# Remainders of the w_up panels: from VectorE to GpSimd, in one kernel of two transformer blocks

### What does this kernel compute?

```python
def swiglu(h, w_up, w_down):
    a, b = jnp.split(h @ w_up, 2, axis=-1)
    return (jax.nn.silu(a) * b) @ w_down

# first block
h2 = modulate(rmsnorm(x, g_ffn[l]), mod[:, 3, None], mod[:, 4, None])
x = x + mod[:, 5, None] * swiglu(h2, w_up[l], w_down[l])      # w_up: 1024 x 5632, w_down: 2816 x 1024
...
# second block: modulation from c, a matrix-vector product with mod_w (1024 x 6144 for each layer)
```

### What does the change do?

The function that forms the remainder of a `w_up` panel is taken off VectorE, where it stood in the residual ahead of the feed-forward part (panels 0 and 1) and in each pair of panels. GpSimd forms the same 22 remainders in the same order, two halves each, ahead of its other work. VectorE keeps the modulation panels, the evictions, the remainders of the activations and those of `w_down`.

```diff
-            def lo_up(p):
-
-                for j in range(2):
-                    half = slice(j * D, (j + 1) * D)
-                    dve.wait_ge(sems["up_hi"], 2 * p + j + 1)
-                    ins = TT(wd_split[:, p % 2, 1, half], slot(UP[p])[:, half], wd_split[:, p % 2, 0, half].bitcast(f32), SUB)
-                ins.then_inc(sems["up_lo"], 1)
-
-            residual("proj", 16, (1, 3), {5: lambda: lo_up(0), 6: lambda: lo_up(1)})
+            residual("proj", 16, (1, 3))
...
                 mod_between(1, 16)
-                if n + 1 < FT // 2:
-                    lo_up(2 * n + 2)
-                else:
+                if n + 1 == FT // 2:
                     lo_down(0)
...
                 if n >= 2:
                     hf_lo(n - 2)
-                if n + 1 < FT // 2:
-                    lo_up(2 * n + 3)
-                else:
+                if n + 1 == FT // 2:
                     lo_down(1)
...
             pool.dma_start(subT, a["subT"][0]).then_inc(sems["sub_in"], 16)
 
+            for p in range(FT):
+                for j in range(2):
+                    half = slice(j * D, (j + 1) * D)
+                    pool.wait_ge(sems["up_hi"], 2 * p + j + 1)
+                    ins = pool.tensor_tensor(wd_split[:, p % 2, 1, half], slot(UP[p])[:, half],
+                                             wd_split[:, p % 2, 0, half].bitcast(f32), SUB)
+                ins.then_inc(sems["up_lo"], 1)
             pool.wait_ge(sems["modulated"], 1)
```

### What did one profiled run look like?

The page is one execution under the profiler, slowest core; times in us unless marked ns, Lnnn a source line. Parts: engine busy times, 40 slices in busy tenths (PEclk is TensorE's granted clock), DMA queues, the critical chain, the costliest instruction groups (busy, mean ns, idle before and its releaser), DMA issues.

```text
span 2612.0 us, 43051 instructions
## 1 busy us (share of the span) xinstructions
PE 2536.4 (97%) x15972; PEld 2268.9 (87%) x15972; DVE 1767.5 (68%) x3535; ACT 1239.3 (47%) x2429; POOL 79.4 (3%) x42
## 2 busy tenths in 40 slices
PE   8999999999999999999999998999999999999997
PEld 4587889988889999999888887679999999888886
DVE  3672668865359977786788874538986777555554
ACT  2322124342244467775444443333547776555554
POOL 0000000000050000000000000014000000000000
PEclk9999999999999999999999999689999999999998
DMA  6562567656334544344777754122554344555553
GB/s 262 193 242 81 203 228 279 235 203 238 116 129 148 183 173 142 135 145 163 272 280 275 270 218 150 49 97 99 188 182 158 134 145 143 183 192 192 193 193 111
DMA packets 65351, 471.69 MB, mean 181 GB/s; under 512 B 7296, under 2 KB 7552, under 8 KB 8240
## 3 DMA queue, kind: packets, MB, share of 16 engines
q1 hardware_dynamic: 64656, 467.85, 49.6%
q10 hardware_dynamic: 272, 1.05, 0.1%
q0 software_dynamic: 272, 0.69, 0.1%
HBM read 468.51 MB, written 1.05 MB: 180 GB/s over the span
## 4 chain that ended last, share of the span: by engine, by line
PE 93%; DVE 5%; ACT 1%; issue 1%; DMA 0%; SPq 0%; DVEq 0%
PE bank L648 27%; PE bank L723 27%; PE bank L510 6%; PE bank L880 5%; PE bank L660 4%; PE bank L789 4%; PE bank L675 3%; PE bank L911 2%; PE bank L520 2%; PE bank L1017 2%; PE bank L494 1%; PE bank L456 1%; PE bank L974 1%; DVE macc L1625 1%; PE bank L526 1%
## 5 line engine op out<-in xcount | busy, mean ns | idle before, releaser
L648 PE MATMUL bank<-h_split,t_split 128*128 128x256 f32 x6144 | 771.8, 285 | 4.8 <-DVE t_split L1857 4.8
L648 PEld LDWEIGHTS bank<-h_split,t_split 128*128 128x128 f32 x6144 | 745.5, 191 | 6.8 <-DVE t_split L1857 6.1
L1857 DVE TENSOR_TENSOR t_split<-ring,t_split 128x1024 fp32r<-128x1024 f32 x512 | 624.6, 1221 | 159.0 <-ACT t_split L1185 157.5
L723 PE MATMUL bank<-t_split,w_split 128*128 128x512 f32 x3072 | 703.9, 390 | 0.0
L723 PEld LDWEIGHTS bank<-t_split,w_split 128*128 128x128 f32 x3072 | 574.7, 188 | 118.9
L1190 ACT ACTIVATE t_split<-ring 128x1024 fp32r<-128x1024 f32 x256 | 271.6, 1061 | 357.9 <-PE bank L723 290.2
L1185 ACT ACTIVATE t_split<-ring 128x1024 fp32r<-128x1024 f32 x256 | 271.1, 1059 | 294.1 <-PE bank L648 273.9
L1889 DVE TENSOR_TENSOR w_split<-arena,w_split 128x256 fp32r<-128x256 f32 x256 | 108.8, 425 | 223.6 <-ACT w_split L1192 223.6
L1112 ACT ACTIVATE arena<-bank 128x256 f32<-128x256 f32 (+2 forms) x160 | 64.3, 405 | 352.1 <-PE bank L675 67.5
L1625 DVE SCALAR_TENSOR_TENSOR macc<-ring,cact,macc 128x256 f32<-128x256 f32 x336 | 162.9, 485 | 12.0
L880 PE MATMUL bank<-h_split,wd_split 128*128 128x256 f32 x1056 | 129.4, 284 | 4.0 <-ACT h_split L1412 4.0
(11 more groups left out here) (298 smaller groups left out, 2815.8 us busy)
## 6 DMA issues: line engine op xcount, KB each, us to landing
ring<-in_peer_u SPq DMA_DIRECT2D x128, 1024.0 KB, 4.9
ring<-in_peer_v SPq DMA_DIRECT2D x128, 1024.0 KB, 4.9
ring<-in_w_mod SPq DMA_DIRECT2D x24, 1024.0 KB, 5.0
ring<-in_mod_w SPq DMA_DIRECT2D x24, 1024.0 KB, 4.9
arena<-in_mod_w SPq DMA_DIRECT2D x24, 1024.0 KB, 6.5
ring<-in_w_in SPq DMA_DIRECT2D x22, 1024.0 KB, 4.9
ring<-in_w_up SPq DMA_DIRECT2D x22, 1024.0 KB, 5.0
ring<-in_peer_wq SPq DMA_DIRECT2D x16, 1024.0 KB, 5.0
```

The source lines that it names most:

```text
L648: last = mm(bank[:, 0:T], u[:, a_, k, :], h_split[:, b_, k, :], start=(k == 0 and a_ + b_ == 0), stop=(k == KT - 1 and a_ == 1))
L723: last = mm(BK[2 * tt + hf][:, :], w_split[:, j, a_, tt * P:(tt + 1) * P], t_split[:, 1 - j, b_, hf * 512:(hf + 1) * 512], start=(first an ...
L1857: TT(t_split[:, 1 - j, 1, :].rearrange("p (k c) -> p k c", k=KT), ring[:, r, :].rearrange(view, k=KT, j=2)[:, j], t_split[:, 1 - j, 0, :]. ...
```

### How long did it take before?

| | before |
|---|---|
| median of 3 runs | 2613.04 us (2612.5 to 2615.88) |
| profiled execution: its own time | 2613.86 us |
| its span | 2612.0 us |
| granted clock of TensorE, mean | 0.977 of full speed |
| TensorE matmul busy | 2536.4 us (97%) |
| VectorE busy | 1767.5 us (68%) |
| ScalarE busy | 1239.3 us (47%) |
| GpSimd busy | 79.4 us (3%) |

### What was predicted before the run?

The prediction took TensorE to bound the up-projection; ten pairs delayed 2.6 us each make 26 us, raised to 30 for imperfect fit and lost clock. From 2613 this gave 2643 us, range 2612 to 2668.

### Faster or slower?

The edit cost 0.61% of the run time.

| | before | after |
|---|---|---|
| median of 4 runs each | 2612.88 us (2612.5 to 2615.88) | 2629.5 us (2627.69 to 2633.74) |
| span of the profiled execution | 2612.0 us | 2631.9 us |
| ratio, 95% interval | | 1.0061 [1.0049, 1.0073] |

The kernel became 16.6 us slower. The profiled execution after is the longest of the four, so its span is read stage by stage: the up-projection runs from 370.94 to 518.90 us, 148.0 us, against 131.4 before (369.97 to 501.4). The stage is 16.5 us longer. Of the profiled span's other 3.4 us, 1.0 lies ahead of the stage and is there by 349.6 us, before GpSimd's first remainder at 355.16; the rest lies behind it, where the two kernels are the same.

The account below looks back on a forecast made before the run.

Parts of the forecast that it names:

- TensorE bounds the up-projection, and relief of VectorE gains nothing: Up-projection: TensorE is busy 111.00 of 111 us, VectorE 91.73, so relieving VectorE cannot by itself shorten the stretch.
- GpSimd's four halves, 9.6 us, fit into a pair's 11.65 us, and the remainder comes in time: Each pair of up-projection panels: at 2389 ns per half beside busy VectorE, GpSimd's work would hide, time staying at 2613.
- Two instructions that both need the second operand from SBUF run one after the other: Up-projection: GpSimd's halves and VectorE's modulation panel and activations' remainder, almost all with two SBUF operands, would not overlap.
- The delay reaches TensorE through the eviction behind the modulation panel: Up-projection: the second panel's banks are evicted after the modulation panel on VectorE, so its delay reaches TensorE.
- A pair of panels would need 14.2 us, 2.6 more, and ten pairs 26 us: Up-projection: 9.6 + 0.35 + 3.61 + 0.68 us run serially per pair, against TensorE's 11.65; 26 us over ten pairs.
- TensorE may lose clock after its pauses: Up-projection: TensorE's clock may drop after waits; this and an imperfect fit bring the loss to 30 us in all.

### Why was the prediction right, and one term of it was not?

The main cause of the 16.6 us: GpSimd's subtractions work on SBUF, and each holds a VectorE instruction with two SBUF inputs (and the plain multiplication that begins a sum) until it ends, so the modulation sum that runs beside them takes up to 14 us (2.49 + 11.67) in place of 4.0, and the evictions behind it on VectorE come late for TensorE: 10.5 us of waits, and 4.6 us of lower clock behind them. With the running sum moved to PSUM alone, so that a step has one SBUF input, the changed kernel took 2614.04 us, as fast as the kernel before at 2614.21. With GpSimd doing 44 subtractions that nothing uses beside the kernel before, that kernel took 2668.81.

- *TensorE bounds the up-projection, and relief of VectorE gains nothing.* Right. With the hold taken away (the running sum in PSUM) VectorE is busy 51.29 of 111 us instead of 91.73, and the time is that of before.
- *GpSimd's four halves, 9.6 us, fit into a pair's 11.65 us, and the remainder comes in time.* Right: the subtractions took 2505 ns in the mean, and none of TensorE's waits was for a remainder.
- *Two instructions that both need the second operand from SBUF run one after the other.* Right of VectorE, which waits; GpSimd hardly does (2505 against 2402 ns). Steps of the sum took 0.50 us while GpSimd paused and about 2.5 us while it worked, the activations' remainder went from 0.68 to as much as 2.21 us, and cutting GpSimd's instructions in half cut the longest step from 2634 to 1540 ns. The Trainium skill (SBUF — State Buffer, section Who interferes with whom) says that a VectorE instruction with two SBUF inputs contends with a GpSimd instruction that reads SBUF; the runs agree, since these instructions were held and the evictions, with one input in PSUM, kept their 0.42 us beside it. As all GpSimd instructions here both read and write SBUF, no run shows that it is the reading that holds.
- *The delay reaches TensorE through the eviction behind the modulation panel.* Right: five waits, 10.5 us, all for these evictions, though the profile names a copy of ScalarE at three of them.
- *A pair of panels would need 14.2 us, 2.6 more, and ten pairs 26 us.* Wrong in size; with this term the forecast came to 30 us where 16.6 were measured: TensorE's waits were 10.5 us, not 26. Two things are missing in the sum. A held step and the GpSimd half that holds it are not added in full: a half of 2.57 us and the step beside it were both over 2.87 us after the half's start, and the next half began at once, 0.3 us ahead of the step's end. So VectorE's turn, from the start of the activations' remainder to the end of the sum, took 12.8 to 12.9 us in three of the pairs that were held, not 14.2; it took 15.1 in the one into which five halves fell. And the collisions do not fill every pair: once TensorE waits, the next panel's high part comes later, GpSimd pauses (7.00 us ahead of 435.91), and one modulation sum runs undisturbed in 3.61 us. From 453.76 to 507.26 only every second pair began with a wait, of 1.7 us.
- *TensorE may lose clock after its pauses.* Right: three pairs took 12.90 to 13.00 us in place of 11.45, 4.6 us in all, where the forecast had 4 us for this and an imperfect fit together. Over 427 to 440 us, behind a wait of 3.94 us, the granted clock was 0.87 in the mean of its two levels, 1.2 and 2.4 GHz. After waits of 1.47 and 1.73 us the pair took 11.44 us and lost nothing, nor did it after one of 1.84 us in the run with GpSimd's instructions cut in half; what tells these from the two of 1.70 that did lose stays open.

### What carries over to other kernels?

Work that is moved to an idle GpSimd is not free beside a VectorE that runs instructions with two SBUF inputs: each such instruction can wait for the whole GpSimd instruction that is under way, so look for what stands behind them in VectorE's order. Where the move is wanted all the same, give VectorE one operand in PSUM (here this took the whole loss away) or make GpSimd's instructions short (here this took most of it away). And ask first whether the engine that is relieved sets the time; here TensorE was busy 111.00 of 111 us before the change, and nothing could be won.

### What was not expected of the hardware?

- A plain multiplication by a scalar, with one SBUF tensor as input and its output in SBUF, is held too: it went from 0.35 to 2.49 us beside GpSimd. With its output in PSUM it took 0.47 us and was not held. The Trainium skill (SBUF — State Buffer, section Who interferes with whom) counts `tensor_scalar` among the operations that can enter a mode in which VectorE uses the ports that it shares with GpSimd, and the held rows agree.
- GpSimd pays little for the conflict: its subtractions went from 2402 ns, with the sum in PSUM, to 2505 ns, while a held step of VectorE went from 485 to about 2500.
- Cut in half, a GpSimd subtraction did not take half the time: 1437 ns in the mean for 128x512 against 2505 for 128x1024. That is 185 ns over half. The shortest piece took 1262 ns, 86 over half of the least that a 128x1024 took with the sum in PSUM (2352); where the rest comes from was not tested.
